# Second latent tile in contiguous halves, own blocks alternating with shift tiles, first query weights in halves

## The diff under test

The second latent tile is stored on the host as two contiguous halves of 256 tokens and is loaded into two tiles at the same place. The square of the first context block is issued before the scaling of the first latent tile. Three own blocks, then two and two, stand between the shift tiles, in place of one, three and three; block 7 sums its squares in bank 5. The first query weights are loaded as two halves along the contraction, and the first halves of query blocks 0 and 1 are multiplied ahead of the second halves.

```diff
@@ buffers and first loads
+    xh1 = [at(f"xh1_{i}", [128, 16, 256], BF16, SL[3] + 8192 * i) for i in range(2)]
...
-            for i, key in enumerate(("xb1", "xb1b")):
-                P.dma("gpsimd", key, xb[1][:, :, 256 * i:256 * i + 256],
-                      k3(dr["xT"][1], 512)[:, :, 256 * i:256 * i + 256])
+            for i in range(2):
+                load(f"xh{i}", xh1[i], dr["xT"][1][:, 4096 * i:4096 * i + 4096])
@@ kv_raw, kv_other: x is now a function of the block
-    def kv_raw(x, n, w, t, k, v, r):
+    def kv_raw(x, n, w, t, k, v, r, ahead=False):
...
-        square(0)
+        if not ahead:
+            square(0)
...
+        def x(blk):
+            tile, o = (xh1[blk // 2], blk % 2) if t == 1 else (xb[t % 3], blk)
+            return tile[:, :, o * 128:o * 128 + 128]
@@ own_block
-        kv = kv_mm(ub[j % 2][:], wkv2)
+        kv, b = kv_mm(ub[j % 2][:], wkv2), 6 + j % 2 if j < 7 else 5
...
-            P.mm(bank(6 + j % 2, 128), ones_bf[:], sq[:, kc, :], kc == 0, kc == KC - 1, kc == KC - 1)
+            P.mm(bank(b, 128), ones_bf[:], sq[:, kc, :], kc == 0, kc == KC - 1, kc == KC - 1)
...
@@ order of the work
     P.act(hH[:], xh, AF.Square)
+    P.act(sqx[0][:], ctx_block(0), AF.Square)
...
-    kv_raw(xctx, 2, wkv3, 1, lambda blk: kcx[:, :, blk, :], lambda blk: vcx[blk][:], rsc)
+    kv_raw(ctx_block, 2, wkv3, 1, lambda blk: kcx[:, :, blk, :], lambda blk: vcx[blk][:], rsc, True)
...
     own_square(0)
-    own_block(0)
+    for j in range(3):
+        own_block(j)
     mod_tile(wsm[0], 0, 5)
     load("wsm0", wsm[0], dr["w_mod"][2])
-    for j in range(1, 4):
+    for j in range(3, 5):
         own_block(j)
     mod_tile(wsm[1], 4, 5)
     load("wsm1", wsm[1], dr["w_mod"][3])
-    for j in range(4, 7):
+    for j in range(5, 7):
         own_block(j)
     mod_tile(wsm[0], 8, 5)
     shift_copy(0, 12)
     own_block(7)
-    load("wq0", wq[0], dr["w_in"][0])
+    for i in range(2):
+        P.dma("gpsimd", f"wq0{i}", wq[0][:, 8 * i:8 * i + 8, :], k3(dr["w_in"][0], 512)[:, 8 * i:8 * i + 8, :])
@@ queries
+    def q_mm(i, a, b):
+        half, blk = i // 8, i % 8
+        for kc in range(a, b):
+            P.mm(bank(i % 4), hT[blk // 4][:, kc, (blk % 4) * 128:(blk % 4) * 128 + 128], wq[half][:, kc, :], kc == 0,
+                 kc == KC - 1, kc == b - 1)
+
     def q_step(i):
...
+        if i == 0:
+            q_mm(0, 0, 8)
+            q_mm(1, 0, 8)
+        q_mm(i, 8 if i < 2 else 0, KC)
@@ host
+    def halves(a):
+        a[1] = a[1].reshape(128, KC, 2, 256).transpose(0, 2, 1, 3).reshape(128, KC * 512)
+        return a
```

More of the change, by code:

```diff
@@ L472, in kv_scale @@
         P.act(v, kv[1], AF.Copy, scale=r)
-    def kv_raw(x, n, w, t, k, v, r):
+    def kv_raw(x, n, w, t, k, v, r, ahead=False):
         def square(blk):
-            P.act(sqx[blk % 2][:], x[:, :, blk * 128:blk * 128 + 128], AF.Square)
-        square(0)
+            P.act(sqx[blk % 2][:], x(blk), AF.Square)
+        if not ahead:
+            square(0)
         for blk in range(n):
-            kv = kv_mm(x[:, :, blk * 128:blk * 128 + 128], w)
+            kv = kv_mm(x(blk), w)
             if blk + 1 < n:
@@ L488, in kv_other @@
     def kv_other(t):
-        kv_raw(xb[t % 3], 4, wkv2, t, lambda blk: kraw[t][:, :, blk, :], lambda blk: V[:, 2 + t * 4 + blk, :, 0:128],
+        def x(blk):
+            tile, o = (xh1[blk // 2], blk % 2) if t == 1 else (xb[t % 3], blk)
+            return tile[:, :, o * 128:o * 128 + 128]
+        kv_raw(x, 4, wkv2, t, lambda blk: kraw[t][:, :, blk, :], lambda blk: V[:, 2 + t * 4 + blk, :, 0:128],
                rsx[t % 2])
@@ L567, in own_block @@
         for kc in range(KC):
-            P.mm(bank(6 + j % 2, 128), ones_bf[:], sq[:, kc, :], kc == 0, kc == KC - 1, kc == KC - 1)
+            P.mm(bank(b, 128), ones_bf[:], sq[:, kc, :], kc == 0, kc == KC - 1, kc == KC - 1)
         kv_scale(rsx[t % 2][:, blk:blk + 1], total, kv, kraw[t][:, :, blk, :], V[:, 2 + t * 4 + blk, :, 0:128])
-        P.act(rbc, bank(6 + j % 2, 128), AF.Ln, scale=1.0 / D, bias=eps_sb[:, 0:1])
+        P.act(rbc, bank(b, 128), AF.Ln, scale=1.0 / D, bias=eps_sb[:, 0:1])
         P.act(rbc, rbc, AF.Exp, scale=-0.5)
@@ L616, in ctx_norm, with ctx_block @@
             P.tt(V_, rotk[0][:, h, 0:2, :], kcx[:, h, :, :], kg_sb.unsqueeze(1).broadcast_to([128, 2, 128]), ALU.mult)
+    def ctx_block(blk):
+        return xctx[:, :, blk * 128:blk * 128 + 128]
     P.act(hH[:], xh, AF.Square)
+    P.act(sqx[0][:], ctx_block(0), AF.Square)
     for blk in range(4):
@@ L680, in flush @@
             pend.pop(0)()
-    def q_step(i):
[L683 to L688, removed]
+    def q_mm(i, a, b):
[3 more added lines that the diff above has]
+                 kc == KC - 1, kc == b - 1)
+    def q_step(i):
+        half, blk, b = i // 8, i % 8, i % 4
+        if i == 0:
+            q_mm(0, 0, 8)
+            q_mm(1, 0, 8)
+        q_mm(i, 8 if i < 2 else 0, KC)
         for hd in range(4):
@@ L1156 @@
         m.update({
-            "xT": tiled(xb[other].T, 512), "xq": tiled(xb[t0:t0 + OWN].T, 256),
+            "xT": halves(tiled(xb[other].T, 512)), "xq": tiled(xb[t0:t0 + OWN].T, 256),
             "xown": np.ascontiguousarray(xb[t0:t0 + OWN]), "ctxT": tiled(ctx[b].T, CTX)[0],
```

## What the kernel has to compute

```python
shift, scale, gate = adaln_params(c, w_mod[layer], b_mod[layer])
h = rms_norm(x, norm_g[layer]) * (1.0 + scale[:, None, :]) + shift[:, None, :]
q, k, v, ga, b, cg, hh, gc = split_proj(h @ w_in[layer])
q, k, v = qk_heads(q, k, v, q_norm_g[layer], k_norm_g[layer])
q = axial_rope(q, row, col)
k = axial_rope(k, row, col)
attn = jax.nn.silu(ga) * latent_attention(q, k, v, kc, vc)
conv = conv_branch(b, cg, hh, gc, conv_w[layer])
y = jnp.concatenate([attn, conv], axis=-1) @ w_out[layer]
x = x + gate[:, None, :] * y
```

## Where the time went without the edit

| | |
|---|---|
| time, median of 3 runs | 998.12 us (997.56 to 1000.23) |
| profiled execution, its own time | 1003.41 us |
| its span (slowest core, core 4) | 1001.9 us |
| spans of the eight cores | 985.8 to 1001.9 us |
| TensorE busy, 168 to 194 us | 20.70 of 26.00 us |
| TensorE busy, 194 to 236 us | 41.36 of 42.00 us |
| TensorE busy, 236 to 253 us | 9.58 of 17.00 us |
| DMA share, 82 to 120, 120 to 168, 168 to 194 us | 1.12, 0.96, 0.93 |
| DMA share, 194 to 236, 236 to 253 us | 0.80, 0.85 |

### Profiler output for the unedited kernel

The page is one execution under the profiler, slowest core; times in us unless marked ns, Lnnn a source line. Parts: engine busy times, 40 slices in busy tenths (PEclk is TensorE's granted clock), DMA queues, the critical chain, the costliest instruction groups (busy, mean ns, idle before and its releaser), DMA issues.

```text
span 1001.9 us, 18204 instructions; the slowest of 8 cores (985.8 to 1001.9 us)
## 1 busy us (share of the span) xinstructions
PE 887.8 (89%) x6897; PEld 494.4 (49%) x7020; DVE 441.4 (44%) x735; ACT 534.9 (53%) x834; POOL 55.1 (6%) x63
## 2 busy tenths in 40 slices
PE   0057899797999979999999999999999999999996
PEld 0023444464454434444444444666666666666652
DVE  0112012267788975775555686462211113222236
ACT  0033666556477582000011013889999878878854
POOL 1100000000000000110111112000000000000002
PEclk9998999889899989999999999899999999999998
DMA  9999999996964266647775551942110602020124
GB/s 150 168 170 153 169 156 323 183 157 107 174 124 103 67 148 136 127 96 125 127 126 99 102 108 30 170 126 64 64 54 23 221 2 84 2 85 22 65 84 168
DMA packets 20629, 116.78 MB, mean 117 GB/s; under 512 B 1856, under 2 KB 5952, under 8 KB 13760
## 3 DMA queue, kind: packets, MB, share of 16 engines
q0 software_dynamic: 10608, 83.89, 46.4%
q1 hardware_dynamic: 9936, 31.73, 9.1%
HBM read 177.48 MB, written 12.58 MB: 190 GB/s over the span
## 4 chain that ended last, share of the span: by engine, by line
PE 67%; DMA 14%; ACT 7%; DVE 6%; issue 4%; POOL 0%; ACTq 0%; another core or an unknown queue 0%; DVEq 0%; SPq 0%; POOLq 0%
PE PS L173 66%; DMA wst<-w_mod 8%; ACT PT L192 4%; DMA wsm<-w_mod 3%; DVE kraw L195 2%; DMA xc<-xown 2%; DMA wq<-w_in 2%; DVE t2k L195 1%; DVE ssk L215 1%; ACT sqx L192 1%; PE PS L176 1%; ACT junkq L192 1%; ACT kraw L192 0%; ACT sqk L192 0%; POOL mixC L195 0%
## 5 line engine op out<-in xcount | busy, mean ns | idle before, releaser
L192 ACT ACTIVATE PT<-PS,smx 128x1024 bf16<-128x1024 f32 x272 | 294.7, 1113 | 52.5 <-PE PS L173 49.7
L173 PE MATMUL PS<-hT,wcv 128*128 128x512 bf16 x998 | 227.2, 378 | 1.0
L173 PEld LDWEIGHTS PS<-V,PT 128*128 128x128 bf16 x2176 | 146.8, 99 | 64.3 <-issue 11.1
L173 PE MATMUL PS<-V,PT 128*128 128x130 bf16 x2176 | 168.9, 222 | 0.7 <-ACT PT L192 0.4
L173 PE MATMUL PS<-qT,KT 128*128 128x512 bf16 x513 | 158.0, 385 | 4.8 <-ACT PT L192 2.2
L173 PEld LDWEIGHTS PS<-hT,wcv 128*128 128x128 bf16 x1024 | 98.4, 97 | 117.6
L173 PE MATMUL PS<-wkv,xb 128*128 128x512 bf16 x371 | 91.2, 402 | 29.7 <-DMA xb<-xT 25.8
L208 DVE SCALAR_TENSOR_TENSOR gacc<-wgt,s_f,gacc 128x256 f32<-128x256 bf16 x120 | 72.4, 603 | 12.6
L173 PEld LDWEIGHTS PS<-qT,KT 128*128 128x128 bf16 x544 | 49.9, 99 | 54.8 <-issue 14.7
L192 ACT ACTIVATE sqx<-xb 128x2048 bf16<-128x2048 bf16 x24 | 44.9, 1900 | 57.4 <-DMA xb<-xT 51.5
L173 PE MATMUL PS<-wo,mixC 128*128 128x512 bf16 x237 | 73.4, 385 | 2.4 <-DVE mixA L195 1.3
(11 more groups left out here) (138 smaller groups left out, 841.9 us busy)
## 6 DMA issues: line engine op xcount, KB each, us to landing
wcv<-w_conv POOLq DMA_DIRECT2D x8, 2048.0 KB, 16.0
xb<-xT POOLq DMA_DIRECT2D x5, 2048.0 KB, 40.1
wst<-w_mod POOLq DMA_DIRECT2D x4, 2048.0 KB, 38.7
x<-xq POOLq DMA_DIRECT2D x4, 2048.0 KB, 30.0
wsm<-w_mod POOLq DMA_DIRECT2D x4, 2048.0 KB, 22.5
wgt<-w_gate POOLq DMA_DIRECT2D x8, 1024.0 KB, 15.6
wo<-w_out POOLq DMA_DIRECT2D x4, 2048.0 KB, 18.0
out<-xo SPq DMA_DIRECT2D x14, 512.0 KB, 2.8
```

The source lines that it names most:

```text
L173: self.op("tensor", lambda e: e.matmul(out, lhsT, rhs, start=start, stop=stop), [out], [lhsT, rhs], signal)
L192: self.op("scalar", lambda e: e.activation(out=out, in_=in_, func=func, **kw), outs, ins)
```

## Timing with the edit

New time over old: 0.993, so faster.

The change makes the kernel faster by 0.7%: 992.21 us against 999.38 us (medians of five runs each on one chip), ratio 0.993 with a 95% interval of 0.9914 to 0.9945. The changed kernel was measured again on another chip beside one of the experiments: 991.28 against 1000.05 us, ratio 0.9888 (0.9842 to 0.9933).

The account below looks back on a forecast made before the run. The prediction took TensorE to wait for weight transfers, not arithmetic, where the change acts. Query weights issued sooner (8.6 us) plus their halves (3.6), less about 1 us for shared queues, gave 11 us: 987 us, range 982 to 993.

Parts of the forecast that it names:

- 8.6 us for query weights that are issued sooner: Before the query stage: block 7 ends at 223 us instead of 231.8, so query weights are issued about 8.6 us before 236.1.
- 3.6 us for loading them in halves: First query blocks: 16 matmuls run before the second half of the weights lands, worth about 3.6 us.
- about 1 us: Deduction from the summed gain, about 1 us, for tables and transfers sharing the queues.
- The main cause: First shift tile: TensorE waits for weight transfers; own blocks 1 and 2 fill that wait, so query weights issue 8.6 us sooner.
- The early square of the context tile: Context block: with block 7's separate bank, takes out one or two waits of 1.5 us each, overlapping with the transfers.
- That what ends earlier at the first query matmul ends as much earlier at the output: After the first query matmul: work runs on in order, so what ends earlier there should end earlier at the output.
- The rival: Four transfers after 193.4 us go singly at 16.2 us each; query weights land 5.9 us later, time 1004 us; slower: 0.04.
- the bank of block 7: Block 7: with the early context square, its separate bank takes out one or two waits of 1.5 us each, overlapping with transfers.
- the contiguous halves of the second latent tile: Latent tile load: may bring the third latent tile a little sooner, overlapping with the transfers; no size given.

## Looking back

### Why the prediction was right in direction and too large in size

The forecast was 987 us, 11 us less than before; measured were 7.2 us on the chip of the first runs (992.21) and 8.8 us on a second. The sum was 8.6 us for query weights that are issued sooner, plus 3.6 us for loading them in halves, less about 1 us.

**The main cause was named rightly.** An own block is the work on the keys and values of 128 own tokens. Putting own blocks 1 and 2 into the wait for the first tile of shift weights lets block 7, the last, end sooner, and block 7 frees the place of the first query weights. The order of the blocks alone, put into the kernel before, took the time from 1000.05 to 993.45 us, 6.6 us of the 8.8 that the whole change gained on that chip. Its trace shows why: the DMA engines, busy for 0.46 of the stretch from 228 to 240 us before (mean of the cores), are busy for 0.95 of it. With everything but the new order the share is 0.51. The gain is idle time of the transfers that is now used; that TensorE no longer waits is how it came about. The parts do not add up: everything but the order still gained 5.1 us on another chip (1003.13 to 997.99 us), and where that came from no run shows.

**The size of that term, 8.6 us, was taken from one core.** The forecast put the issue of the query weights on core 4 at 227.5 us; there it came at 228.6, and its gain was 7.5 us. But that core had been the last of the eight before (231.9 to 236.1 us); in the mean the issue moved by 5.1 us, from 233.7 to 228.5. Since the time is that of the slowest core, the extreme core was the right one to look at, but its whole gap could not be had: the latest issue is now that of core 7, at 230.0, 6.1 us sooner than the latest before. With the order alone the issue moved by 7.4 us in the mean (to 226.3, on another chip), so part of the shortfall is probably the work of the square that comes next.

**The early square of the context tile was forecast to remove a wait of 1.5 us; it made a longer one.** The wait did go (1.58 us before the sums of the first context block on core 4, none after). But ScalarE takes its operations in order in this trace, and the square waits for the context tile, so the scaling of the first latent tile stood behind it: TensorE idled 5.37 us before the context block on core 4 (4.6 to 6.2 us on the eight cores), the clock behind it lay partly at the lower level (granted clock 0.68 from 96.7 to 101.9 us; 16 matmuls took 5.25 us instead of 3.61), and from 120 to 144 us the transfers ran dry (share 0.88 instead of 0.94, and 1.01 with the square taken out). With the square taken out, the own blocks began about 6 us sooner and the preparation of the rotary tables 3.4 us sooner than in a run with it on the same chip; that kernel took 990.53 us, 0.9876 of the time before. This is the step that failed: the forecast left the square out of its sum, as a gain that overlaps with the transfers, and it cost about 3 us, an estimate, because the changed kernel did not run on that chip. The Trainium skill, "TensorE: Matmul & The Clock Gate", states in its section on the 16 sub-arrays that ScalarE's queue is a strict FIFO. The trace agrees: ScalarE idled 18.11 us at the square, the last 10.7 of them with the input of the scaling ready.

**The query weights in halves were priced at 3.6 us; they brought about 2.2 us to the first query normalisation.** That normalisation is VectorE's first instruction on a query block. With the weights in one piece VectorE, its rotary tables ready, waited 2.2 us (mean) for the first query block, and in the changed kernel it does not wait for that block but for the tables, issued 8 us behind the weights and landed at 250.2 us on core 4. "About 1 us for tables and transfers sharing the queues" was too little: without the tables the first normalisation came some 1.7 us before the point at which they would have been ready.

**That what ends earlier at the first query matmul ends as much earlier at the output was not so.** The first query matmul moved by 11.5 us on core 4 (252.45 to 240.93; it now needs only half of the weights), the first normalisation by 7.6. From there VectorE paces the stage: to its last rotation of a query block it needs 61.5 to 61.9 us on every core of all eight profiles.

The rival, that the transfers are the limit themselves and the query weights land at 258.3 us, was half right. Once the gap is closed the DMA engines are busy for 0.88 to 1.03 of each stretch from 84 to 250 us (means of the cores), and with the square taken out for 1.00 to 1.04. But the 16.2 us from the issue of one tile to its landing are not the pace of several in a row: at the 162 GB/s of core 4 from 184 to 228 us a tile of 2.1 MB takes 12.9 us (an estimate), and the weights landed at 246.0 us there.

Not tried alone: the bank of block 7 and the contiguous halves of the second latent tile. The bank did take out its wait: 1.5 us before the first shift matmuls on every core before, and with the order alone, none in the changed kernel. What that is worth in time is not shown. In the changed kernel no core waits for the third latent tile, nor does one with the square taken out, where TensorE reaches that tile at 117.4 us on core 4; with the strided halves, before and with the order alone, all cores waited for it until 118.2 to 121.2. Those kernels ran on different chips and differ in more than the tile, so the gain is argued, not shown.

### What to carry to other kernels

Where a stage is bound by transfers, look for the stretch in which the DMA share drops, and move the work that frees the next buffer ahead of it; a wait of the compute engine elsewhere may be only its shadow. An operation put "early" on an in-order engine is early only if its input is there; otherwise everything behind it is late. Mark the end of a stage by the instruction from which the rest runs at a fixed length, on every core, and not by the first instruction that happens to move.

### What the runs showed of the hardware that was not expected

The second latent tile as two strided halves (rows of 512 bytes at the destination) made the DMA engines busier than as contiguous halves: from 84 to 120 us a share of 1.12 to 1.13 at 157 to 162 GB/s in both kernels with strided halves, against 1.01 to 1.03 in all six runs with contiguous ones, at 170 to 174 GB/s in the changed kernel and 161 to 174 over the six, with 20,629 and 16,933 packets in all. The share tells the two forms apart on every core; the rate hardly does. The square also brought the load of ScalarE's table onto the path: 1.28 us, which before was done by 80.8 us on core 4. The Trainium skill, "ScalarE: Activation LUTs", section "What ACT_TABLE_LOAD costs", gives 1283 ns for it, and the trace agrees. The drain of some 1380 ns that the page adds does not show here: the load starts 0.02 us behind the square and the next activation 0.01 us behind the load, and the measurement decides.
